# Expert layer: the first 128 tokens through gathered rows on VectorE, the other 384 through all experts on TensorE

### Which function is being tuned?

```python
PEER_HEADS, N_KEYS, PEER_TOPK = 8, 128, 16        # N_EXPERTS = 128 * 128
def chunk(xc):                                    # 128 tokens
    q = (xc @ w_query).reshape(c, PEER_HEADS, 2, D_HALF)
    sc = jnp.einsum('chpd,hpkd->chpk', q, sub_keys)
    sv, si = lax.top_k(sc, PEER_TOPK)
    cand = sv[:, :, 0, :, None] + sv[:, :, 1, None, :]         # 256 candidates a head
    cidx = si[:, :, 0, :, None] * N_KEYS + si[:, :, 1, None, :]
    fv, fi = lax.top_k(cand, PEER_TOPK)
    idx = jnp.take_along_axis(cidx, fi, axis=-1)
    g = jax.nn.softmax(fv, axis=-1)
    a = jax.nn.gelu(jnp.einsum('chkd,cd->chk', u_tab[idx], xc), approximate=False)
    return jnp.einsum('chk,chkd->cd', g * a, v_tab[idx])
```

### Which lines change?

The dense computation covers tiles 1 to 3 (384 tokens). For tile 0, GpSimd gathers for each of 128 (head, choice) pairs the chosen row of `u` for each of 128 tokens (128 rows of 4 KB) by an indirect DMA; VectorE takes its dot product with the token's normed input, which lies in two PSUM banks. The dots are spread over the choices of tiles 1 to 3 and over the gates. After the gates, 128 rows of `v` are gathered and added by VectorE, five in each expert group. The expert sums of the dense tiles stay in six PSUM banks through all 32 groups, and VectorE adds them once. Twenty-four groups instead of 20 are computed early, and the low halves of the expert items after those are made by VectorE alone.

```diff
-CAND_BANKS = 9
+CHOICE_BANKS = (9, 13, 13, 13)
+DENSE_TILES = range(1, TILES)
+DENSE = SEQ - P
+ROWS_U, ROWS_V = 3, 5
+DOTS_PER_TILE = 18
+SUMS_PER_GROUP = 5
-EARLY = 20
+EARLY = 24
-QUADS = SEQ // 4
+QUADS = DENSE // 4
-OCTS = SEQ // OCT
+OCTS = DENSE // OCT
 ALL_ON_POOL = range(WEIGHTS_BEFORE_PEER - 5, WEIGHTS_BEFORE_PEER + 2 * EARLY - 3)
+ALL_ON_VECTOR = range(WEIGHTS_BEFORE_PEER + 2 * EARLY - 3, WEIGHTS_BEFORE_PEER + EXPERT_ITEMS)
...
+        rows_u = [place(f"row_{n}", 18432 + n * 4096, [D]) for n in range(ROWS_U)]
+        rows_v = rows_u + [place(f"row_{n}", 67584 + (n - ROWS_U) * 4096, [D]) for n in range(ROWS_U, ROWS_V)]
+        CHOICE_RING, OUT_RING, SUM_RING, HIDDEN_RING = range(4, 8), range(4, 6), range(6), range(6, 8)
+        first_x = banks[:, 2 * 512:4 * 512]
...
+        def dots_at(octet):
+            return min(DOTS_IN_CHOICE + (octet + 1) * (PAIRS - DOTS_IN_CHOICE) // (OCTS - 2), PAIRS)
+        def sums_at(at, part):
+            return min(max(SUMS_PER_GROUP * (at - 1) + part, 0), PAIRS)
... (TensorE: hidden values)
-                    last = mm3(b, both(w, every, slice(at, at + P)), both(xt, every, i), i == 0, i == CHUNKS - 1)
+                    last = mm3(b[:, 0:DENSE], both(w, every, slice(at, at + P)), both(xt, every, i, slice(P, SEQ)), i == 0,
+                               i == CHUNKS - 1)
... (TensorE: expert sums)
+            e.wait_ge(*of("dotted", PAIRS - 1))
+            def sum_products(at, second, v, tile, half):
                 w = weight[at % 2]
+                for j in (2 * second, 2 * second + 1):
+                    f = (j % 2) * D + half * 512
+                    last = mm3(bank("sum", tile, half), both(w, every, j, block(tile - 1)), both(v, every, slice(f, f + 512)),
+                               at == 0 and j == 0, at == GROUPS - 1 and j == J - 1)
+                return last
... (VectorE)
+            def dot(n):
+                x = rows_u[n % ROWS_U][:, :]
+                e.wait_ge(*of("row_u_loaded", n))
+                V.tensor_tensor_reduce(out=x, in0=x, in1=first_x, scale=1.0, scalar=0.0, op0=ALU.mult, op1=ALU.add,
+                                       accum_out=row_value[:, n:n + 1]).then_inc(*made("dotted", n))
...
+                def beside(part):
+                    if tile > 0:
+                        fills.upto(DOTS_PER_TILE * (tile - 1) + DOTS_PER_TILE * part // 12)
...
+                        V.scalar_tensor_tensor(out=r, in0=x, scalar=value, in1=r, op0=ALU.mult, op1=ALU.add).then_inc(
+                            *made("row_summed", n))
...
+            for at in range(GROUPS - 1):
                 weigh(at + 1)
+                fills.upto(sums_at(at, 2))
+                weight_low(at + 1)
+                after_item()
+                fills.upto(sums_at(at, 3))
+                after_item()
+                fills.upto(sums_at(at, 5))
... (GpSimd)
+            def gather(name, n, rows, table_of_rows):
+                G.indirect_dma_start(rows[n % len(rows)][:, :], None, table_of_rows,
+                                     bass.IndirectOffsetOnAxis(ap=row_index[:, n:n + 1], axis=0)).then_inc(
+                    *landed(name, n % len(rows), n))
+            def rows_of_u():
+                e.wait_ge(*of("rows_wanted"))
+                e.wait_ge(*of("first_x"))
+                for n in range(PAIRS):
+                    if n >= ROWS_U:
+                        e.wait_ge(*of("dotted", n - ROWS_U))
+                    gather("row_u_loaded", n, rows_u, t["u_rows"])
+                    yield
```

More of the change, by code:

```diff
@@ L251, in build @@
         gate = [place(f"gate_{n}", 76288 + n * 2048, [SEQ]) for n in range(4)]
-        hidden = [place(f"hidden_{n}", n * 8192, [J, SEQ]) for n in range(AHEAD)]
+        hidden = [place(f"hidden_{n}", n * 6144, [J, DENSE]) for n in range(AHEAD)]
+        rows_u = [place(f"row_{n}", 18432 + n * 4096, [D]) for n in range(ROWS_U)]
+        rows_v = rows_u + [place(f"row_{n}", 67584 + (n - ROWS_U) * 4096, [D]) for n in range(ROWS_U, ROWS_V)]
+        second_sum = place("second_sum", 75776, [D])
+        row_index = place("row_index", 84480, [PAIRS], U32)
+        row_gate = place("row_gate", 84992, [PAIRS])
+        row_value = place("row_value", 85504, [PAIRS])
         sub_keys = place("sub_keys", 24576, [2 * PHEADS, KEYS])
@@ L266, in build @@
         gate_sum = place("gate_sum", 61440 + 512 * len(names), [2, PHEADS])
-        pair_t = place("pair_t", 79424, [3, SEQ])
-        staged = [place(f"staged_{n}", 24576 + n * 16384, [KEYS, GATE_T]) for n in range(2)]
-        hot_i, hot_j = ([place(f"{name}_{n}", 57344 + (at + n) * 4096, [OCT, KEYS]) for n in range(2)]
+        pair_t = place("pair_t", 79872, [3, DENSE])
+        staged = [place(f"staged_{n}", 30720 + n * 16384, [KEYS, GATE_T]) for n in range(2)]
+        hot_i, hot_j = ([place(f"{name}_{n}", 63488 + (at + n) * 4096, [OCT, KEYS]) for n in range(2)]
                         for name, at in (("hot_i", 0), ("hot_j", 2)))
[L273 to L276, removed]
+        gate_in = [place(f"gate_in_{n}", 30720 + n * 6144, [GATE_CHUNKS, J * GATE_T]) for n in range(2)]
+        weight = [(place(f"weight_high_{n}", 43008 + n * 12288, [J, DENSE], F32R),
+                   place(f"weight_low_{n}", 43008 + n * 12288 + 6144, [J, DENSE], F32R)) for n in range(2)]
+        spill = nc.dram_tensor("spilled_hidden", [SPILLED, P, J * DENSE], F32, kind="Internal").ap()
         gates = nc.dram_tensor("expert_gates", [GATE_CHUNKS, KEYS, KEYS, GATE_T], F32, kind="Internal").ap()
-        g_final = place("g_final_row", 0, [D])
-        final_normed, final_squared = norm_buffers("final", 4096)
+        g_final = place("g_final_row", 67584, [D])
+        final_normed, final_squared = norm_buffers("final", 18432)
         pos_i = place("pos_i", 65536, [TILES], I32)
@@ L650, in choices_turned @@
                     hidden_chunk(*early[next(next_early)], CHOICE_RING)
+                if tile not in DENSE_TILES:
+                    return
                 b = take("choice", tile, ring=CHOICE_RING)
@@ L661, in tensor_program @@
                     choices_turned(tile - 1)
-                for _ in range(CAND_BANKS - LATE_BANKS):
+                for _ in range(CHOICE_BANKS[tile] - LATE_BANKS):
                     hidden_chunk(*early[next(next_early)], CHOICE_RING)
@@ L696, in tensor_program @@
                 hidden_chunk(g, j)
-            for at, g in enumerate(ORDER):
-                w = weight[at % 2]
[L699 to L723, removed]
@@ new lines, in tensor_program @@
+            for tile in DENSE_TILES:
+                for half in range(2):
+                    take("sum", tile, half, ring=SUM_RING)
+            e.wait_ge(*of("dotted", PAIRS - 1))
+            def sum_products(at, second, v, tile, half):
+                w = weight[at % 2]
+                for j in (2 * second, 2 * second + 1):
[3 more added lines that the diff above has]
+                return last
@@ new lines, in tensor_program @@
+            for at in range(GROUPS - 1):
+                for second in range(2):
+                    n, v = weights()
+                    e.wait_ge(*of("low_weight", at))
+                    for tile in DENSE_TILES:
+                        for half in range(2):
+                            if at == 0 and second == 0:
+                                e.wait_ge(*of("vacant", "sum", tile, half))
+                            last = sum_products(at, second, v, tile, half)
+                    last.then_inc(*made("item_used", n))
+                    k.same("item_done", (n,), ("item_used", n))
+                k.same("group_summed", (at,), ("item_used", n))
@@ L724, in tensor_program @@
                 if is_late(at):
                     for j in range(J):
-                        hidden_chunk(ORDER[at + AHEAD], j)
+                        hidden_chunk(ORDER[at + AHEAD], j, HIDDEN_RING)
+            pair = [weights() for _ in range(2)]
+            e.wait_ge(*of("low_weight", GROUPS - 1))
+            for tile in DENSE_TILES:
+                for half in range(2):
+                    for second, (n, v) in enumerate(pair):
+                        last = sum_products(GROUPS - 1, second, v, tile, half)
+                    last.then_inc(*fill("sum", tile, half))
+                if tile == TILES - 2:
+                    for _ in range(5):
+                        next(final_steps)
@@ L728, in tensor_program @@
+            for n, _ in pair:
+                k.same("item_done", (n,), ("filled", "sum", TILES - 1, 1))
             for _ in final_steps:
@@ L1032, in scalar_program @@
             key_scores(2 * PHEADS - 1)
+            e.wait_ge(*of("filled", "keys", 2 * PHEADS - 1))
+            A.dma_start(rows_u[ROWS_U - 1][:, :], t["rows"][0:1, row["g_ffn_row"]].to_broadcast([P, D])).then_inc(
+                *landed("ffn_gain_loaded", 0))
             def hidden_values(g, j, at=None):
@@ L1043, in hidden_values @@
                     e.wait_ge(*of("spilled", g - AHEAD))
```

(134 more changed lines are left out.)

38 lines of the change are left out of this document (23 added, 15 removed).

### What does the profiler show before the change?

One profiled execution on the slowest core, in us unless ns is written; L12 is line 12 of the kernel. 1 busy time (PEld: TensorE's weight loads), 2 busy tenths in 40 slices (PEclk: granted clock), 3 DMA queues, 4 the chain that ended last, 5 costly groups with the idle time before them and its releaser, 6 DMA issues. The chain is left out here.

```text
span 2736.6 us, 29538 instructions
## 1 busy us (share of the span) xinstructions
PE 2605.8 (95%) x12036; PEld 2143.1 (78%) x12036; DVE 1521.8 (56%) x2220; ACT 968.7 (35%) x1254; POOL 675.2 (25%) x264
## 2 busy tenths in 40 slices
PE   6989998999999999999999999999998977899998
PEld 5647887888888887888888888888886756688886
DVE  3564447998677765555554555445664283533234
ACT  3453333333366664222222222222224343432222
POOL 3001334344422221222222222222214202322221
PEclk9999999999999999999999999999998977899999
DMA  4102332233345455344444344444532200222321
GB/s 160 47 16 81 108 108 93 78 139 139 147 177 215 188 212 183 122 156 154 152 140 139 139 153 142 152 139 169 185 116 85 97 27 24 85 93 93 106 95 46
DMA packets 106646, 334.98 MB, mean 122 GB/s; under 512 B 5264, under 2 KB 70928, under 8 KB 72976
## 3 DMA queue, kind: packets, MB, share of 16 engines
q1 hardware_dynamic: 31536, 225.46, 23.1%
q10 hardware_dynamic: 74976, 107.65, 10.8%
HBM read 279.61 MB, written 53.48 MB: 122 GB/s over the span
## 5 line engine op out<-in xcount | busy, mean ns | idle before, releaser
L2024 POOL TENSOR_TENSOR low<-raw,high 128x1024 fp32r<-128x1024 f32 (+1 forms) x211 | 605.6, 2871 | 1818.4 <-ACT high L859 1434.2
L1351 DVE TENSOR_TENSOR low<-raw,high 128x1024 fp32r<-128x1024 f32 x169 | 440.4, 2608 | 842.5 <-ACT high L860 842.5
L422 PE MATMUL bank<-xt_high,high 128*128 128x512 f32 x1736 | 697.0, 401 | 13.6 <-POOL xt_low L2036 13.6
L423 PE MATMUL bank<-xt_low,high 128*128 128x512 f32 x1736 | 681.3, 392 | 0.0
L424 PE MATMUL bank<-xt_high,low 128*128 128x512 f32 x1736 | 680.6, 392 | 0.0
L859 ACT ACTIVATE high<-raw 128x1024 fp32r<-128x1024 f32 x169 | 178.8, 1058 | 768.5 <-PE bank L424 768.3
L422 PEld LDWEIGHTS bank<-xt_high,high 128*128 128x128 f32 x1736 | 329.3, 190 | 90.1 <-POOL xt_low L2036 14.8
L422 PE MATMUL bank<-high,weight_high 128*128 128x512 f32 x1024 | 398.4, 389 | 1.3 <-DVE weight_low L1699 1.3
L424 PE MATMUL bank<-high,weight_low 128*128 128x512 f32 x1024 | 398.4, 389 | 0.0
L423 PE MATMUL bank<-low,weight_high 128*128 128x512 f32 x1024 | 398.3, 389 | 0.0
L424 PEld LDWEIGHTS bank<-xt_high,low 128*128 128x128 f32 x1736 | 328.8, 189 | 69.5
(11 more groups left out here) (235 smaller groups left out, 2789.0 us busy)
## 6 DMA issues: line engine op xcount, KB each, us to landing
raw<-in_weights SPq DMA_DIRECT2D x83, 1024.0 KB, 4.8
raw<-in_u_tiles SPq DMA_DIRECT2D x64, 1024.0 KB, 4.8
raw<-in_v_experts SPq DMA_DIRECT2D x64, 1024.0 KB, 4.7
expert_gates<-staged ACTq DMA_DIRECT2D x16, 2048.0 KB, 6.9
gate_in<-expert_gates ACTq DMA_DIRECT2D x32, 1024.0 KB, 6.5
spilled_hidden<-hidden ACTq DMA_DIRECT2D x17, 1024.0 KB, 3.8
hidden<-spilled_hidden ACTq DMA_DIRECT2D x17, 1024.0 KB, 6.3
resid<-in_x SPq DMA_DIRECT2D x4, 512.0 KB, 6.3
```

The lines of the kernel that those rows point to most:

```text
L422: T.matmul(o, l[0], r[0], start=start, stop=False)
L423: T.matmul(o, l[0], r[1], start=False, stop=False)
L1351: V.tensor_tensor(l[:, part], raw_items[n % RAW][:, part], h[:, part].bitcast(F32), ALU.subtract).then_inc(*made("low_by_vector", n))
L2024: G.tensor_tensor(l[:, part], raw_items[n % RAW][:, part], h[:, part].bitcast(F32), ALU.subtract).then_inc(*made("low_by_pool", n))
```

### How long did it take before?

| | before |
|---|---|
| median of three runs | 2742.2 us |
| the profiled execution, its own time | 2738.37 us |
| its span | 2736.6 us |
| TensorE matmul busy | 2605.8 us (95%) |
| TensorE weight load busy (overlaps) | 2143.1 us (78%) |
| VectorE busy | 1521.8 us (56%) |
| ScalarE busy | 968.7 us (35%) |
| GpSimd busy | 675.2 us (25%) |
| moved by DMA | 334.98 MB, 122 GB/s in the mean |

### What did the forecast say?

TensorE was taken to set the pace in the expert stages. Removing 372 us of its work gives 2370 us; adding 60 us of waits for choices and 35 us in the sums gives 2465 us, range 2385 to 2590 us.

### Did it help?

The edit saved 8.2% of the run time.

The changed kernel takes 2516.34 us (median of four runs, 2514.83 to 2517.33) against 2742.03 us for the kernel before: a ratio of 0.918, 95% interval 0.9168 to 0.9191, or 226 us less. The profiled execution took 2517.33 us with a span of 2515.4 us.

The account below looks back on a forecast made before the run.

Parts of the forecast that it names:

- What is taken from TensorE: Expert sums, hidden and gate matmuls: a quarter less TensorE work, 174, 164 and 34 us, 372 us off the path.
- VectorE's own work while choosing holds TensorE: Choices: VectorE needs 71 us a tile with 18 dots, TensorE 54 us, so TensorE waits about 60 us in all.
- The base of 48 us: Choices: VectorE, already 83 to 95% busy, was put at some 48 us for one tile before any dots.
- The gathers' latency: Gathers for the first tile: priced only if run one at a time, 6.3 us each; otherwise no time was added.
- VectorE and the transfers in the expert sums: Expert sums: VectorE about 14.5 us against TensorE's 16.3 a group, transfers at 368 GB/s; 35 us added over groups with row sums.
- The limit of 350 GB/s: Transfers in the expert sums: 147 GB/s took a share of 0.42, so some 350 GB/s would be all.
- Slower, if gathers run one at a time: Choices, gates, sums: 256 gathers take 1613 us against 1125 us to hide them, 488 us back, 2858 us; chance slower 0.07.

### Why was the prediction right, and which of its terms were not?

The forecast was 2465 us, range 2385 to 2590; measured were 2516 us. The main cause of the gain is that TensorE, which set the pace, lost a quarter of its expert work: with all work for the first 128 tokens left out, the kernel takes 2371.6 us against 2742.0, so the dense part alone gives 371 us. What the kernel shows, 226 us, is that less 145 us for the first tile's work, and the larger part of the 145 us is the gathers of `u`: with the dots kept at full size and those gathers left out it takes 2414.0 us, 102 us less.

The prediction gave back 95 us where 145 came: 60 for the choices (measured 78, against the kernel without the first tile's work), 35 for the expert sums (7), nothing for the gates (60). Its direction and its main term were right; that the total still lies within the range owes something to luck, since one error took from the other.

- *What is taken from TensorE: 372 us.* Right: 371 us, or 367 between the profiled spans. The assumption under it, that a matmul of 384 columns goes at 173 ns where one of 512 takes 226 ns, held: 464 matmuls in 80 us, 172 ns.
- *VectorE's own work while choosing holds TensorE, 60 us.* The prediction set 71 us of VectorE a tile (48 of choices and 18 dots) against 54 of TensorE; three tiles of 17 us are 51, which it put at about 60. The wait came (73 us), but that its size was near is luck, for its cause was mostly another. A tile with its 18 dots takes VectorE 62 us where no row is gathered, and TensorE then waits 30 us; with the gathers a tile takes 79 us. With GpSimd's low halves cut to 16 columns, VectorE's instructions for a tile and its dots are busy for 56 us, hardly more than TensorE's 54. The base of 48 us is the distance from one tile's choices to the next before the change (144.7 us for three), in which VectorE also waited 20 us for ScalarE and some of its instructions took longer than elsewhere, by about 17 us in all.
- *The gathers' latency: not in the sum.* This is the step that failed. The prediction looked at gathers one at a time (2858 us) and let buffers in flight speak against that, with no price between. A gather is issued only when the dot three places earlier has freed its buffer, lands 6.3 us later (median), and before that GpSimd, in its order, may be waiting for ScalarE or be in a 4.6 us low half. VectorE waited 112 us for rows, half of it in the gates, for which the sum had no term; TensorE waited 39 us there, and its granted clock was 0.93 from 840 to 1140 us. Six buffers while choosing brought 35 us back. With GpSimd's low halves cut to 16 columns 83 of the 112 us of waits stayed. How the waits divide is an estimate from the timelines: GpSimd's order made up to 35 of 54 us while choosing and up to 17 of 56 in the gates, the way to landing with three buffers the rest.
- *VectorE and the transfers in the expert sums, 35 us.* Too much: without the row sums and their gathers the kernel takes 2506.2 us, 10 us less. The limit of 350 GB/s, worked out from a share of 0.42 at 147 GB/s, did not hold: TensorE was full for 100 us while 386 GB/s moved.
- *Slower, if gathers run one at a time.* It did not happen: 128 gathers of `v` with five buffers, spread over the groups, left VectorE 3.5 us of waits.
- *Not seen:* a saving on an engine that waits anyway is not paid out. With the hidden matmuls at 512 columns again, 164 us more for TensorE, the kernel takes 2572.6 us, only 56 us more; 90 of 128 chunks of hidden values are computed in the choices and gates, where TensorE otherwise waits. The same room can be filled: with the last eight groups' hidden values computed there too and six row buffers it takes 2382.1 us, a ratio of 0.8689 to the kernel before.

### What carries over to other kernels?

When work moves from a full engine to another, write out for each stage which engine then sets its length, and give the freed engine later work to fill the stages that it no longer sets. Price a gather that feeds a short operation as a ring (buffer freed, issue in its engine's order, landing, use) and count whether the buffers cover its length; a mean rate that fits does not answer this. Take an engine's work in a stage from its instructions, not from the time the stage took.

### What did the runs show of the hardware?

The clock: after a wait of 27.4 us TensorE's first matmuls of 384 columns stand 0.32 us apart, at a granted clock of 0.50 from 661.2 to 665.0 us (the level of 1.2 GHz); then 0.17 us, at 0.98 from 665.0 to 672.0 us (the level of 2.4 GHz). From the timeline of the kernel after:

```profile
661.28 0.45 PE L684 MATMUL banks<-tables,first 128*128 128x128 f32 x1 [27.43 <-DVE gate_w L1727]
...
664.51 0.52 PE L449 MATMUL banks<-xt_high,low 128*128 128x384 f32 x1
664.83 0.52 PE L447 MATMUL banks<-xt_high,high 128*128 128x384 f32 x1
...
666.42 0.33 PE L449 MATMUL banks<-xt_high,low 128*128 128x384 f32 x1
666.59 0.34 PE L447 MATMUL banks<-xt_high,high 128*128 128x384 f32 x1
```

VectorE and GpSimd: one comparison of VectorE while choosing took 7.36 us where the same instruction elsewhere takes 2.28 us. It began at 709.43 us, just ahead of a low half of GpSimd from 710.01 to 714.63 us, and ended 2.2 us after it (timelines of the kernel after):

```profile
709.43 7.36 DVE L1704 TENSOR_TENSOR same<-tables,a_f 128x2048 f32<-128x2048 f32 x1
```

```profile
710.01 4.62 POOL L2137 TENSOR_TENSOR low<-raw,high 128x2048 fp32r<-128x2048 f32 x1
```

With GpSimd's low halves cut to 16 columns all eight of these comparisons take 2.28 to 2.29 us; with them, two of eight take longer (7.36 and 4.26 us). The Trainium skill, "SBUF — State Buffer", section "SBUF: two separate sides", says that VectorE, in an instruction with two inputs in SBUF, and GpSimd share a pair of ports as an exclusive lock, which the one that starts first holds for its whole instruction. The two durations agree with such a lock; the starts do not, since VectorE's record begins 0.58 us ahead, and no run here shows why.

Gathers: an indirect DMA of 128 rows of 4 KB holds GpSimd 0.94 us for a row of `u` and 1.36 us for a row of `v` (medians), and lands in 6.3 and 7.9 us (medians), 4.0 us at the least. The Trainium skill, "DMA: Bandwidth & Descriptors", section "Anatomy of one DMA — SWDGE (gpsimd) path", fits 2.0 us and the bytes over 436 GB/s for a DMA issued there, an estimate of 3.2 us for these 512 KB; the measured landings are longer in every case, in traffic of 120 to 386 GB/s.

Transfers: 383 GB/s over 400 us, at a DMA share of 1.00, left TensorE without a gap. So the share read at low traffic gave no limit here: 147 GB/s at 0.42 would have made it 350.
